# One plain MLP chunk in place of two, and halved loads for the last two weight pairs, in a decoder step on eight cores

### What is the reference?

```python
def merge_and_mlp(h, gates, y_a, y_b, y_c, w_out, norm_mlp_g, w_up, w_down):
    mixed = gates[0] * y_a + gates[1] * y_b + gates[2] * y_c
    h = h + mixed @ w_out
    hn = rmsnorm(h, norm_mlp_g)
    return h + jnp.square(jax.nn.relu(hn @ w_up)) @ w_down     # w_down: 4096 x 1024
```

### Which lines change?

Three things. The plain chunks of the down projection are chunk 7 alone, in place of 1 and 5: tiles 118, 119, 126, 127, 133, 137, 141, 145 become split, and 130, 131, 139, 147 plain. The hidden operand follows: chunks 1 and 5 go through `hids`, chunk 7 through `hidw`. And pairs 72 and 73 (tiles 144 to 147) are loaded as two halves of 512 KB each; the first half raises the pair's old semaphore, the second a new one, for which the consumers of the odd tile wait.

```diff
-WHOLE_HIDDEN = (1, 5)
+WHOLE_HIDDEN = (7,)
+HALVED = 2
...
+        w_last = [sem(f"w_last{i}") for i in range(HALVED)]
...
         def await_raw(eng, u):
             if u == 0:
                 eng.wait_ge(w_first, 16)
+            elif u % 2 and u // 2 >= NPAIR - HALVED:
+                eng.wait_ge(w_last[u // 2 - NPAIR + HALVED], 16)
             else:
                 eng.wait_ge(w_in[u // 2 % RING], 16 * (u // 2 // RING + 1))
...
             def load_pair(n):
                 if n >= RING:
                     sp.wait_ge(tile_done, 2 * (n - RING + 1))
+                if n >= NPAIR - HALVED:
+                    sp.dma_start(ring[:, n % RING, 0], x["w"][n, :, 0:KC * P]).then_inc(w_in[n % RING], 16)
+                    sp.dma_start(ring[:, n % RING, 1], x["w"][n, :, KC * P:]).then_inc(w_last[n - NPAIR + HALVED], 16)
+                    return
                 sp.dma_start(ring[:, n % RING].rearrange("p a k -> p (a k)"), x["w"][n]).then_inc(w_in[n % RING], 16)
```

### What does the profiler show before the change?

How to read it: one execution, slowest core, us unless ns; L and a number is a source line. 1 busy time by engine, 2 the same in 40 slices (tenths; PEclk the granted TensorE clock), 3 DMA queues, 4 the chain that set the end, 5 groups by cost and what they waited for, 6 DMA issues and landing times.

```text
span 352.7 us, 4922 instructions; the slowest of 8 cores (347.0 to 352.7 us)
## 1 busy us (share of the span) xinstructions
PE 339.3 (96%) x1869; PEld 238.7 (68%) x1869; DVE 238.8 (68%) x325; ACT 186.5 (53%) x287; POOL 48.0 (14%) x62
## 2 busy tenths in 40 slices
PE   7799999999999999999998999989999999999993
PEld 7677767777989888899744664544455554446983
DVE  0589694358859662576979567897777775766562
ACT  2679443455474452455159555743576655554631
POOL 3007401457310273100000000000000000000000
PEclk9699999999999999999999999999999999999999
DMA  7999796776996579889999879999999999999901
GB/s 191 334 330 333 248 262 242 207 248 180 264 330 214 164 242 303 235 229 258 329 337 321 248 259 332 328 335 317 352 350 347 337 338 347 338 332 334 370 28 32
DMA packets 18077, 98.10 MB, mean 278 GB/s; under 512 B 2923, under 2 KB 3255, under 8 KB 8693
## 3 DMA queue, kind: packets, MB, share of 16 engines
q1 hardware_dynamic: 13685, 83.38, 72.0%
q0 software_dynamic: 3776, 13.89, 13.1%
q10 hardware_dynamic: 592, 0.51, 0.6%
HBM read 96.82 MB, written 6.44 MB: 293 GB/s over the span
## 4 chain that ended last, share of the span: by engine, by line
PE 78%; DVE 8%; DMA 7%; issue 3%; ACT 3%; DVEq 0%; ACTq 0%
PE bankM L1363 45%; PE bankB L1363 25%; DMA ring<-in_w_dram 7%; DVE rlow L993 4%; PE bankR L1363 3%; PE bankZ L1363 3%; ACT whi L670 1%; PE bankB L1366 1%; PE bankR L1366 1%; DVE mtmp L996 1%; DVE mix L993 1%; DVE h L993 1%; ACT L891 0%; ACT lg L837 0%; DVE lg L996 0%
## 5 line engine op out<-in xcount | busy, mean ns | idle before, releaser
L993 DVE TENSOR_TENSOR rlow<-ring,whi 128x1024 fp32r<-128x1024 f32 (+1 forms) x120 | 139.2, 1180 | 44.4 <-ACT whi L670 43.4
L670 ACT ACTIVATE whi<-ring 128x1024 fp32r<-128x1024 f32 (+1 forms) x120 | 117.7, 1017 | 39.1 <-DMA ring<-in_w_dram 30.5
L1363 PE MATMUL bankM<-whi,xm 128*66 128x512 f32 (+1 forms) x132 | 41.9, 380 | 0.3 <-DVE rlow L993 0.3
L1363 PE MATMUL bankM<-whi,hgs 128*66 128x512 f32 x96 | 35.4, 422 | 0.1
L1363 PE MATMUL bankM<-whi,hids 128*66 128x256 f32 (+1 forms) x144 | 35.1, 332 | 0.0
L1363 PE MATMUL bankB<-xsh,whi 128*128 128x512 f32 (+1 forms) x64 | 25.9, 405 | 3.0 <-DVE xsl L996 3.0
L1363 PEld LDWEIGHTS bankM<-whi,xm 128*66 128x66 f32 x132 | 17.8, 136 | 12.7 <-issue 2.6
L1363 PE MATMUL bankB<-whi,xsh 128*128 128x256 f32 (+1 forms) x72 | 26.3, 365 | 0.0
L610 POOL DMA_INDIRECT kv<-in_kpool_dram,offs x16 | 19.2, 1199 | 46.5 <-DVE offs L1079 22.5
L1363 PE MATMUL bankB<-xsl,whi 128*128 128x512 f32 (+1 forms) x64 | 24.9, 389 | 0.0
L1363 PE MATMUL bankB<-whi,xsl 128*128 128x256 f32 (+1 forms) x72 | 24.8, 344 | 0.0
(11 more groups left out here) (268 smaller groups left out, 556.5 us busy)
## 6 DMA issues: line engine op xcount, KB each, us to landing
ring<-in_w_dram SPq DMA_DIRECT2D x73, 1024.0 KB, 8.0
xr<-in_x_dram SPq DMA_DIRECT2D x8, 257.0 KB, 10.2
out_win_k_dram<-in_win_k_dram POOLq DMA_DIRECT2D x3, 534.0 KB, 6.6
out_win_v_dram<-in_win_v_dram POOLq DMA_DIRECT2D x3, 534.0 KB, 8.1
ring<-in_w_dram SPq DMA_DIRECT2D x2, 512.0 KB, 7.4
brow<-in_bgate_dram SPq DMA_DIRECT2D x3, 264.0 KB
bias<-in_bias_dram SPq DMA_DIRECT2D x1, 704.0 KB, 16.9
out_win_k_dram<-in_win_k_dram POOLq DMA_DIRECT2D x1, 445.0 KB, 8.1
```

Source lines behind the costliest of these rows:

```text
L670: return nc.scalar.activation(out, in_, ACT.Copy, **kw)
L993: return nc.vector.tensor_tensor(out, a, b, op)
L1363: return nc.tensor.matmul(out, lhsT, rhs, start=start, stop=stop, **kw)
```

### How long did it take before?

| what | us |
|---|---|
| median of 3 runs (lowest, highest) | 352.38 (351.07, 352.85) |
| the profiled execution's own time | 354.55 |
| its slowest core's span (core 6) | 352.7 |
| spans of the 8 cores in that execution | 347.0 to 352.7 |
| TensorE busy on core 6, share of the span | 339.3, 96% |
| VectorE, ScalarE busy | 238.8, 186.5 |

### What was predicted before the run?

The prediction took TensorE to bound the down projection; from the runs' median of 352.38 us it subtracted TensorE's 1.3 us, all else priced 0, giving 351.1 us. The range holding 8 in 10 was 349.7 to 352.7 us.

### Faster or slower?

About level: a run takes 0.36% less time than it did.

| | before | after |
|---|---|---|
| median | 352.74 us | 351.17 us |
| lowest (highest after: 352.44) | 351.07 us | 350.49 us |
| the profiled execution's own time | 354.55 us | 350.68 us |
| spans of the 8 cores in it | 347.0 to 352.7 us | 345.8 to 348.9 us |

The ratio is 0.9964, 95% interval 0.9952 to 0.9976: 1.3 us faster, between 0.8 and 1.7. The highest of the runs before, up to 402.7 us, are disturbed ones, which the ratio leaves out and the median of the table does not; so the two medians lie 1.6 us apart, not 1.3. The difference of the two profiled executions, 3.9 us, is mostly luck: their slowest cores had lost unequal time ahead of the stage, which begins at 302.31 on the one and at 299.72 on the other. The stage that the change touches is what to compare.

The account below looks back on a forecast made before the run.

Parts of the forecast that it names:

- What bounds: Down projection, tiles 118 to 147: TensorE sets the pace, one unbroken piece of 44.63 us on every core.
- TensorE's term: Down projection: four plain tiles fewer, 0.33 or 0.32 us saved on each, 1.3 us less in sum.
- ScalarE and VectorE: Four more tiles copied and subtracted, one hidden chunk more, none of it on the path: price 0.
- The narrow places: Tightest spots for VectorE's lows in the down projection: tile 119 with 2.2 us of reserve, tile 143 with 2.3.
- The loads and the halves: Last two pairs: halves, second semaphore and tile 147's shorter way worth 0; tile 146's low 2.8 us early.
- so the shrunken reserve still holds: Tile 146: TensorE arrives 1.62 us sooner, yet its low is still ready 2.8 us early.
- the last low at least 2 us ahead of TensorE: Sign expected in the changed profile: VectorE's last low ends at least 2 us before TensorE needs it.
- The rival of pacing loads: Down projection: loads slower than 3.37 us a pair make tile 146 wait; at 3.5 the gain is gone; chance 0.03.
- The halves' rival: Pairs 72 and 73: halves come one at a time, TensorE waits 2.6 us, ending at 353.7 us; chance 0.06.
- The late-load rival: Last pair lands late in some core, so tile 147's vanished copy and low save up to 2.3 us more; chance 0.07.
- Class: Whole kernel: 0.37% less time, counted as "same" because within about 0.5%, 1.76 us.

Follow-up runs that it names:

- e3: The changed kernel with chunk 1 plain instead of 7 and whole pairs, so the last tile is split: 358.80 us, ratio 0.9964 to the kernel before.
- e4: The changed kernel with no plain chunk in the down projection and whole pairs: 357.89 us, too few runs for a ratio.
- e2: The changed kernel with chunks 1 and 5 plain again, leaving only the halves and their semaphores: 360.20 us, ratio 0.9999 to the kernel before.
- e10: The kernel of e4 again, on a chip where the kernel before took 352.62 us: 350.18 us, ratio 0.9934 to the kernel before.
- e9: The kernel of e10 with the last two pairs loaded as halves: 349.84 us, ratio 0.9924 to the kernel before.
- e1: The changed kernel without its halves, chunk 7 plain and every pair loaded whole: 358.78 us, ratio 0.9975 to the kernel before.
- e11: The changed kernel with the up projection's eight plain tiles split too: 350.59 us, ratio 0.9941 to the kernel before.
- e12: The kernel of e11 with chunk 1 plain in place of 7 and whole pairs: 349.95 us, ratio 0.9937 to the kernel before.

### Why the prediction came out right, point by point, and where it missed

**What bounds.** TensorE paced the down projection, eight equal pieces before and eight equal pieces after. Shown.

**TensorE's term.** Forecast 1.3 us, 44.63 to 43.3; measured 1.35 in the stage (43.28), 1.27 with the step behind it, and 1.3 (0.8 to 1.7) by the ratio. I had said that the end of the stage stays as it is. It doesn't quite: e3, whose last tile is split like the old one's, gains 1.31, so 0.04 of the 1.35 belong to the plain last tile, and it costs 0.08 behind the piece. e3 and e4 show that the term is a count: one chunk more or less, whichever it is, moves the stage by 1.3.

**ScalarE and VectorE.** Priced at 0, and 0. The narrow places were where they were expected: tile 119 (its low ends at 298.85 on core 0, TensorE starts it at 299.53 + 1.39 = 300.92, so 2.1 us of reserve against 2.2 forecast) and 143. There I had written that it stays as it is, at 2.3; it had 2.0, since tile 141, which lies between the end of range 1 and tile 143, became split and takes TensorE 0.32 less. e3, where 141 stays plain, has 2.35 there on all cores.

**The loads and the halves.** Priced at 0; e2 shows it. For the reserve of tile 146 I forecast 2.8 us and core 0 had 2.9. But I had worked it out from one core's landings, and said that the last low would be at least 2 us early; core 7 had 1.4 at tile 146 and 0.6 at 143. The step "so the shrunken reserve still holds" held with less room than stated, and the sign "the last low at least 2 us ahead of TensorE" did not come true on that core. The rival of pacing loads deserved more than its 0.03: e4 and e10 show that taking 1.3 us more from TensorE was enough to bring it about, for 0.3 and 0.6 us, on a core.

**The halves' rival** needed 2.8 us a half to be felt; they landed 1.23 to 1.27 us apart in the change, e2 and e9, less than half the 3.06 between landings of whole pairs. From issue to landing a half took no less than a pair, 9.3 us in the median of the last four on core 0 against 7.7 for the pairs of its page, but TensorE did not wait for one. The Trainium skill ("DMA: Bandwidth & Descriptors", section "Bandwidth") advises transfers of at least 1 MiB. Going below it for the last two pairs cost nothing that shows: e2 has the old 44.63.

**The late-load rival** (2.3 us more for a last tile without preparation) is excluded by e1 against e3, and by e11 against e12.

**Class.** 0.36% is inside the 0.5% that I called "same"; the interval of the ratio, narrower than I had allowed for, does rule out no change at all.

### What carries over to other kernels?

When one engine's piece is equal to the hundredth on all cores, price a change by that engine's spacing alone, and treat everything fed to it as a reserve: count how early each input is, on the worst core and not on one. Work out a rate from starts, not from recorded lengths, which overlap. Ask too what a new piece of preparation is put in front of: the low of tile 87 in e11 delayed an operand and cost over half of what the tiles brought. An edit at the end of a pipeline (a shorter last step, an earlier landing) is worth nothing while the last input arrives early, and the experiment that splits the change in two costs a line.

### What did the runs show of the hardware that I had not expected?

On the chip of e1 to e4 the granted clock of TensorE differed between stages and cores. Core 3 of e1 (columns as in e4 above), the up projection with what precedes it, then the stage from tile 118:

```profile
240.00:305.00 65.00, 64.72 (x255) 33.72 (x253) 46.17 (x58) 37.06 (x54) 0.00 (x0) 0.90 0.94 323
305.00:348.00 43.00, 43.00 (x265) 32.59 (x264) 31.77 (x31) 25.02 (x28) 0.00 (x0) 1.00 0.82 274
```

The second stretch ran at the upper level, 2.4 GHz, throughout; in the first some of the time was granted at less, which makes 0.90 on average, and TensorE was as busy there (64.72 of 65.00). Lower clocks also fell into the stage itself, on core 3 of e3 and on cores 2 and 3 of e4. Comparisons by whole times on that chip had intervals of about 0.4% either way, while the stage, read from the trace on the cores with the full clock, told some 0.05 us apart. What moves the clock there no run of this study tells.
